# Hymba layer on 8 cores: all recurrence output jobs between the key and value pairs, the first score jobs alone, nine more ring slots after the last heavy pair

### What is the reference?

```python
def hybrid_layer(h, mem, ...):
    u = rmsnorm(h, pre_g)
    q_att, k_att, v_att, x_lru, q_mem, z_att, z_lru, z_mem = jnp.split(u @ w_in, idx, axis=-1)
    y_att = windowed_gqa_sink(rope(q_att), rope(k_att), v_att, sink)       # A: attention
    xc = centred_depthwise_conv(x_lru, conv_w, conv_b)                    # B: recurrence
    y_lru = rglru(xc, forward) + rglru(xc, backward)
    y_mem = memory_cross_attention(q_mem, mem, mem_g, w_mem_kv)            # C: memory
    y = concat([rmsnorm(y_att, g_att) * silu(z_att),
                rmsnorm(y_lru, g_lru) * silu(z_lru),
                rmsnorm(y_mem, g_mem) * silu(z_mem)])
    return h + rmsnorm(y @ w_out, post_g)

def memory_cross_attention(q, mem, mem_g, w_mem_kv):
    km, vm = split(rmsnorm(mem, mem_g) @ w_mem_kv)       # 256 memory tokens, 4 heads of 256
    p = softmax(einsum(q, km) * 256 ** -0.5)
    return einsum(p, vm)
```

### Which lines change?

`LIGHTS` now puts 3 light units before every heavy unit of the key block and the value block (96 light units there, 80 before), and the 16 more are recurrence output jobs 18 to 21. Blocks one and two stay as they are. The value block now starts at index 256 and the last heavy unit is index 319. Behind it the first eight score jobs (16 units) stand alone; from index 336 on the list is word for word that of before. Score jobs take turns on both light banks. Nine more ring slots (`LR_LAST`) may be used by units behind the last heavy one; they lie in memory that the last heavy unit frees: four in `x_hl` (`last_x`), three in the tokens' memory (`last_a`), two in the heavy ring's (`last_h`). Each waits on its first use for the last heavy unit to be done. `load_turn` of such units grows from 8 to 16 units ahead. `FIN_AT` moves from 20 to 7 behind `D_AT`.

```diff
-LIGHTS = ([3] * PAIRS, [7] * PAIRS, [2, 3] * (PAIRS // 2), [2, 3] * (PAIRS // 2))
-J_OL2, MK_FIRST = J_OL + 4, 8
+LIGHTS = ([3] * PAIRS, [7] * PAIRS, [3] * PAIRS, [3] * PAIRS)
+MK_FIRST = 8
...
-    lights = iter(first + whole(range(3, J_OL2)))
+    lights = iter(first + whole(range(3, J_MK)))
...
-    rec, att = iter(whole(range(J_OL2, J_MK))), iter(whole(range(J_OA, J_END)))
-    for unit in whole(range(J_MK, J_MV)):
-        order += [unit, next(rec if unit[1] < J_MK + MK_FIRST else att)]
+    att = iter(whole(range(J_OA, J_END)))
+    order += whole(range(J_MK, J_MK + MK_FIRST))
+    for unit in whole(range(J_MK + MK_FIRST, J_MV)):
+        order += [unit, next(att)]
...
-HR, LR, LR_MORE = 3, 7, 8
+HR, LR, LR_MORE, LR_LAST = 3, 7, 8, 9
...
+    if u > HEAVY_UNITS[-1]:
+        return u - min(LR + LR_LAST, SHORT_AHEAD + (u - HEAVY_UNITS[-1]) // 4)
...
+    last.update({s: heavy_end(H_V) for s in range(LR + LR_MORE, LR + LR_MORE + LR_LAST)})
...
-        s = min(range(LR + LR_MORE if u < C_AT else LR), key=lambda i: (last[i], i))
+        room = list(range(LR))
+        if u < C_AT:
+            room += range(LR, LR + LR_MORE)
+        if u > heavy_end(H_V):
+            room += range(LR + LR_MORE, LR + LR_MORE + LR_LAST)
+        s = min(room, key=lambda i: (last[i], i))
...
-FIN_AT = D_AT + 20
+FIN_AT = D_AT + 7
...
+        last_a = T("last_a", [P, 3, 2, BW])
...
+        last_h = T("last_h", [P, 2, 2, BW])
+        last_x = Region(hl_at, hl_end)("last_x", [P, 4, 2, BW])
+        raw_last = [t[:, i, :, :] for t, n in ((last_x, 4), (last_a, 3), (last_h, 2)) for i in range(n)]
...
-            if is_mk(j) or J_OL2 <= j < J_MK:
-                return L[0] if is_mk(j) else L[1]
+            if is_mk(j):
+                return L[(j - J_MK + 1) % 2]
```

More of the change, by code:

```diff
@@ L116, in order_of_units @@
     order += [next(att) for _ in range(OA_AT_GATE)]
-    assert not list(rec) and not list(att)
+    assert not list(att)
     return order + whole(range(J_OM, J_OA))
@@ L153, in ring_of_lights @@
     last = {s: -1 for s in range(LR + LR_MORE)}
+    last.update({s: heavy_end(H_V) for s in range(LR + LR_MORE, LR + LR_MORE + LR_LAST)})
     slots, before = [], []
-    for n, u in enumerate(LIGHT_UNITS):
-        s = min(range(LR + LR_MORE if u < C_AT else LR), key=lambda i: (last[i], i))
+    for u in LIGHT_UNITS:
+        room = list(range(LR))
[4 more added lines that the diff above has]
+        s = min(room, key=lambda i: (last[i], i))
         slots.append(s)
         before.append(last[s])
-        last[s] = n
+        last[s] = u
     return slots, before
-LIGHT_SLOT, LIGHT_BEFORE = ring_of_lights()
 def heavy_end(h):
     return UNIT_OF["H", h, PAIRS - 1]
+LIGHT_SLOT, LIGHT_BEFORE = ring_of_lights()
 def job_end(j):
@@ L252, in hymba @@
         h_end = R.now
+        hl_at = R.now
         x_hl = R("x_hl", [P, XR, 2, 2, SEQ], F32R)
+        hl_end = R.now
         par = R("par", [P, N_PAR])
@@ L349, in hymba @@
         raw_h_in = [sem(f"raw_h_in{s}") for s in range(HR)]
-        raw_l_in = [sem(f"raw_l_in{s}") for s in range(LR + LR_MORE)]
+        raw_l_in = [sem(f"raw_l_in{s}") for s in range(LR + LR_MORE + LR_LAST)]
         hi_ready, lo_ready, unit_done = sem("hi_ready"), sem("lo_ready"), sem("unit_done")
@@ L405, in raw_light @@
             s = LIGHT_SLOT[n]
-            return raw_l[:, s, :, :] if s < LR else raw_more[:, s - LR, :, :]
+            if s < LR + LR_MORE:
+                return raw_l[:, s, :, :] if s < LR else raw_more[:, s - LR, :, :]
+            return raw_last[s - LR - LR_MORE]
         def light_landing(n):
@@ L467, in hymba @@
             if j != J_OA - 1:
-                EVAC_LIGHT.setdefault(job_end(j) + (1 if j < 3 or J_OL2 <= j < J_MV else 2), []).append(j)
+                EVAC_LIGHT.setdefault(job_end(j) + (1 if j < 3 or is_mk(j) else 2), []).append(j)
         EVAC_HEAVY = {heavy_end(h) + (1 if h else 3): h for h in range(H_END)}
@@ L513, in load_light @@
                 if LIGHT_BEFORE[n] >= 0:
-                    sp.wait_ge(unit_done, LIGHT_UNITS[LIGHT_BEFORE[n]] + 1)
+                    sp.wait_ge(unit_done, LIGHT_BEFORE[n] + 1)
                 sp.dma_start(raw_light(n), light_source(j, p)).then_inc(raw_l_in[LIGHT_SLOT[n]], 16)
```

### What does the profiler show before the change?

The page is one execution under the profiler, slowest core; times in us unless marked ns, Lnnn a source line. Parts: engine busy times, 40 slices in busy tenths (PEclk is TensorE's granted clock), DMA queues, the critical chain, the costliest instruction groups (busy, mean ns, idle before and its releaser), DMA issues.

```text
span 892.5 us, 10334 instructions; the slowest of 8 cores (885.5 to 892.5 us)
## 1 busy us (share of the span) xinstructions
PE 831.7 (93%) x3936; PEld 461.6 (52%) x3936; DVE 354.0 (40%) x613; ACT 329.8 (37%) x534; POOL 96.4 (11%) x92
## 2 busy tenths in 40 slices
PE   3999999999999999999999999989899989999764
PEld 1665665545545545766666666644444445555110
DVE  1475243543535252547786654512111121112213
ACT  3545354270726341266757534422111021112111
POOL 0332321000000000001333540000000000000010
PEclk9999999999999999999999999989999999999998
DMA  8999999999999997899998998756999999998995
GB/s 279 339 317 340 319 338 318 330 311 329 325 333 330 328 317 238 259 333 330 306 304 267 299 279 262 232 180 201 316 345 319 338 324 338 323 337 283 323 338 206
DMA packets 75313, 270.71 MB, mean 303 GB/s; under 512 B 8384, under 2 KB 8960, under 8 KB 75008
## 3 DMA queue, kind: packets, MB, share of 16 engines
q1 hardware_dynamic: 73968, 267.80, 92.5%
q10 hardware_dynamic: 1296, 2.25, 0.8%
HBM read 268.96 MB, written 1.05 MB: 303 GB/s over the span
## 4 chain that ended last, share of the span: by engine, by line
PE 71%; DMA 17%; DVE 5%; ACT 4%; issue 2%; POOL 0%; SPq 0%; DVEq 0%; ACTq 0%; POOLq 0%
PE light L584 23%; DMA raw_l<-w_out 16%; PE heavy L603 11%; PE heavy L605 10%; PE heavy L604 10%; PE heavy L584 3%; PE side L634 3%; PE side L678 2%; PE side L710 2%; PE side L584 2%; DMA x_raw<-xT 1%; PE light L567 1%; DVE w_lo L1045 1%; PE side L668 1%; PE side L698 1%
## 5 line engine op out<-in xcount | busy, mean ns | idle before, releaser
L603 PE MATMUL heavy<-x_hl,w_hi 128*128 128x512 f32 (+1 forms) x512 | 188.8, 369 | 3.1 <-DVE w_lo L1045 3.0
L605 PE MATMUL heavy<-x_hl,w_lo 128*128 128x512 f32 (+1 forms) x512 | 179.8, 351 | 0.0
L604 PE MATMUL heavy<-x_hl,w_hi 128*128 128x512 f32 (+1 forms) x512 | 179.4, 350 | 0.0
L584 PE MATMUL light<-raw_l,xa 128*64 128x512 f32 x536 | 129.3, 609 | 14.2 <-ACT xa L805 14.2
L603 PEld LDWEIGHTS heavy<-x_hl,w_hi 128*128 128x128 f32 x512 | 96.5, 188 | 59.9 <-issue 39.9
L604 PEld LDWEIGHTS heavy<-x_hl,w_hi 128*128 128x128 f32 x512 | 96.9, 189 | 10.7 <-issue 1.2
L605 PEld LDWEIGHTS heavy<-x_hl,w_lo 128*128 128x128 f32 x512 | 96.6, 189 | 10.8
L1045 DVE TENSOR_TENSOR w_lo<-raw_h,w_hi 128x1024 fp32r<-128x1024 f32 x64 | 81.4, 1272 | 11.2 <-ACT w_hi L790 8.8
L1066 DVE TENSOR_TENSOR x_hl<-xa,x_hl 128x640 fp32r<-128x640 f32 x48 | 40.4, 841 | 107.8 <-ACT x_hl L811 57.9
L584 PE MATMUL heavy<-raw_l,y_pk_a 128*64 128x512 f32 x256 | 66.9, 616 | 8.1 <-DMA raw_l<-w_out 8.1
L584 PEld LDWEIGHTS light<-raw_l,xa 128*64 128x64 f32 x536 | 34.1, 137 | 77.7 <-issue 77.6
(11 more groups left out here) (236 smaller groups left out, 908.5 us busy)
## 6 DMA issues: line engine op xcount, KB each, us to landing
raw_l<-w_in SPq DMA_DIRECT2D x141, 512.0 KB, 9.7
raw_l<-w_out SPq DMA_DIRECT2D x128, 512.0 KB, 8.8
raw_more<-w_in SPq DMA_DIRECT2D x83, 512.0 KB, 11.3
raw_h<-w_in SPq DMA_DIRECT2D x64, 512.0 KB, 8.3
raw_l<-w_mk SPq DMA_DIRECT2D x32, 512.0 KB, 9.1
raw_l<-w_mv SPq DMA_DIRECT2D x32, 512.0 KB, 9.5
x_raw<-xT SPq DMA_DIRECT2D x16, 512.0 KB, 15.5
m_raw<-memT SPq DMA_DIRECT2D x8, 512.0 KB, 9.6
```

What stands on the lines that cost most here:

```text
L584: mm = pe.matmul(bank[kk * OWN:(kk + 1) * OWN, :], own, w[:, kk, :], start=start, stop=stop)
L603: pe.matmul(acc, wh, u_hi, start=start, stop=False)
L604: pe.matmul(acc, wh, u_lo, start=False, stop=False)
L605: mm = pe.matmul(acc, wl, u_hi, start=False, stop=stop)
```

### How fast was the old version?

| | |
|---|---|
| Median of 3 runs | 900.04 us (900.03 to 920.29) |
| Profiled execution, device time | 894.31 us |
| Its span on the slowest core (core 6) | 892.5 us; all cores 885.5 to 892.5 us |
| Read from HBM per core | 268.96 MB |
| PE busy | 831.7 us, 93% of the span |
| Mean granted TensorE clock of core 6 | 0.987 of 2.4 GHz |

### What did the forecast say?

PE bounds key and value blocks, transfers the rest after the last heavy unit. 598.2 + 2 + 2 + 247.9 + 2 + 10.9 = 863.0 us span, 864.8 profiled, 870 us as median (0.64% above); range 858 to 884.

### Faster or slower?

The edit saved 2.6% of the run time.

| | before | changed | predicted |
|---|---|---|---|
| time, us | 900.0 | 876.0 (876.02, 876.02, 877.54) | 870 (858 to 884) |
| ratio | | 0.9736 [0.9717, 0.9755] | 0.967 |
| profiled execution, us | 894.31 | 876.02 | 864.8 |
| its span, us | 892.5 | 874.2 | 863.0 |

The change makes the kernel 24 us faster, 30 were forecast.

What follows compares the result with a forecast made beforehand.

Steps and rivals of the forecast that it cites:

- PE paces the blocks, +14.6 us: Key and value blocks: 16 more light units at 0.91 us of PE each all count, +14.6 us.
- +2 for a starving key block: Key block: 116.2 us of transfers against 116.9 us of PE, a tie; +2 us taken, bounds 0 and +7.
- The chain through the keys' evacuation: Value block's first heavy matmul waits for the keys' evacuation on DVE behind the scans; 0 taken, 4 us as bound.
- Lost transfer time, 24.8 us: Behind the last heavy unit of the kernel before, 298.0 us passed for 273.2 us of transfers; 24.8 us lost.
- The ring just holds: At the eighth score job's end, 51.5 us behind the last heavy unit: loads at 353, ring allows 357, 6 us spare.
- PE's wait 1.5 us: Behind the last heavy unit, unit 322's wait for a bank shrinks from 3.35 us to 1.5 us.
- three signs that the prediction named for being wrong: Heavy units wait for w_lo in the key block; loads stop during the probabilities' product; saturated rate differs from 332 GB/s.
- 82.3 MB at 332 GB/s: Behind the last heavy unit, 153 units and 2 MB left to load take 247.9 us if DMA engines never run dry.
- Faster transfers from more loads in flight: Rival, behind the last heavy unit: 16 slots lift the rate above 332 GB/s; at 349, 858 us; chance 0.08.
- PE holding the ring back: Rival, behind the last heavy unit: lower clock and waits put PE behind, engines idle 8 us, 878 us; chance 0.11.
- Idle slots: Rival: new slots bring nothing, idle transfer time only moves behind PE's score work; 889 us, chance 0.07.
- Slower than before: Rival, both blocks: mixed loads at 230 GB/s give 928 us, slower than before from 255 GB/s; chance 0.04.

Runs made afterwards that it cites:

- e4: Changed kernel, but all 16 added light units go to the value block, key block back to 2 and 3 by turns; 0.9725 of the kernel before.
- e10: Changed kernel, but 3 and 4 light units by turns in the key block, 2 and 3 in the value block; 0.9696 of the kernel before.
- e6: Kernel before with its old unit order, plus the nine ring slots and the growing lead of loads; 0.9799 of the kernel before.
- e7: Changed kernel with three new ring slots in place of nine (10 in all); 0.9791 of the kernel before.
- e2: Changed kernel's unit order, but the light ring stays at 7 slots and 8 units ahead; 0.9853 of the kernel before.
- e8: Changed kernel with the two light banks of the score jobs swapped; 0.9743 of the kernel before.
- e12: Changed kernel reading the post gain as 2 rows, spread by four matmuls and four ACT copies, in place of 1 MB; 871.93 us, no ratio.

### Why was the prediction right, and what was mis-sized?

*PE paces the blocks, +14.6 us.* Right; `e4` shows the very number. *+2 for a starving key block:* 2.2 to 2.6 measured in the change. The tie was judged rightly (key block 316 GB/s, forecast 320; value block 282, forecast 285), but the price I put on tipping it was not: `e10` tips it and ends no later. The rows of the change show waits for `w_lo` in the key block, 3.1 us on weight loads (PEld) and 1.4 us on PE itself, and one of 1.4 us for `kT`. The chain through the keys' evacuation, for which I took 0 with a bound of 4, did not stop PE's first heavy matmul of the value block; the `kT` wait is a later step, the first attention scores waiting for the keys that POOL rotates, and the kernel before has 0.7 us of it. (In that paragraph of the prediction a heavy unit comes out at 3.7 us, not 3.6, and the chain 3.3 us late, not 4; the term stays 0.) That `e4` and `e10` shift those waits and end within a few us of the change fits a total that is set by bytes from the key block to the end; it is argued, not tested.

*Lost transfer time, 24.8 us, comes back through the slots.* Right: share 1.00 behind the last heavy unit, and `e6` alone takes 15 us out of that stretch. *The ring just holds.* Right in the change (unit 341 ended 52 us behind the last heavy unit, 51.5 were worked out), and `e7` shows how narrow it is, 7 us lost with six slots fewer, at the very place that was worked out. *With 7 slots the engines run dry:* right (`e2`, 12.4 us). *PE's wait 1.5 us:* 1.49; that it matters no more was shown by `e8`. Of the three signs that the prediction named for being wrong two came: heavy units wait for `w_lo` in the key block (PE 1.4 us, 0.7 before the change), and the saturated rate is not 332 GB/s. The loads did not stop during the probabilities' product.

*The mis-sized term is 82.3 MB at 332 GB/s.* On the slowest core the stretch took 862.8 - 603.6 = 259.2 us, and 251.9 (2 + 247.9 + 2) were forecast. The bytes were right: 84.22 less 1.05 MB of output is 83.2 MB, forecast with the 2 us under way 83.0. At the measured 327 GB/s they take 254.3 us, 3.8 more than at 332. The other 4.9 us, for which 2 were allowed, are mostly the drain: cut finely, the windows show a share of 0.89 from 855 us and of 0.06 from 860 us, though the final landing is at 862.8 us, which is 0.6 + 2.5 = 3.1 us idle:

```profile
855.00:860.00 5.00, 3.28 (x14) 0.59 (x12) 0.78 (x2) 0.73 (x2) 0.29 (x1) 1.00 0.89 325
860.00:865.00 5.00, 3.38 (x14) 0.59 (x12) 0.75 (x3) 1.24 (x4) 0.72 (x1) 1.00 0.06 23
```

So the span: start 3.2 us later (335.9 us for 332.7 on the slowest cores), blocks 0.2, behind 7.3, end 11.4 for 10.9, together 11.2 us above the sum of 863.0, and the last landing at 862.8 us where 852 was forecast. The step from 864.8 to 870 by the 0.64% between profile and median had taken in 5.2 us of that, since the profiled execution of before was one with a higher memory rate; the prediction did not know that this was what the step stood for, so that much of its nearness is luck. 6 us remain. One reason is that the step was too small for the new kernel: between its two profiles the kernel before has 295.9 and 297.1 us behind the last heavy unit, 1.2 us more at the lower rate, as part of that stretch waited for PE, while the changed kernel, full of transfers, pays by the sum above the whole 3.8. That is argued, from one pair of profiles of the kernel before and none of the changed one at 332 GB/s.

*The rivals.* Faster transfers from more loads in flight: no, 327 GB/s. The Trainium skill ("DMA: Bandwidth & Descriptors", Where 436 GB/s comes from) gives a core whose neighbour reads as well about 358 GB/s. Here the cores, reading all at once, have 326 or 327 GB/s each from 653 to 800 us at a DMA share of 0.99 or 1.00 with 16 slots, and the slowest had 332 and 327 with 7, so the measurement decides. PE holding the ring back: no, the granted clock stayed at 1.00 there, and in `e8`, where it fell, the time hardly changed. Idle slots: refuted by `e6`. Slower than before: the turning point of 255 GB/s was never near, the blocks ran at 282 to 316.

The lowest ratio is that of `e10_key34_val23`, 0.9696, with an interval that overlaps those of the change. `e12`'s saving touches other instructions, and the two were not run together.

### What carries over to other kernels?

Where a stage paced by PE hands over to one paced by transfers, look at the GB/s of the first tens of us behind the hand-over. Bytes that were not moved there are lost; here ring slots that depend on nothing PE still has to do brought them back, and a stop of PE of 3.35 us then cost about nothing. Moving a unit from the second stage into the first is worth its transfer time less its PE time, here 1.6 less 0.9 to 1.1 us, and no more. Before a sum is hung on a saturated rate, read it in two profiles: 332 or 327 GB/s was 3.8 us of the 7.3 by which the longest stage overran.

### What did the runs show that was not expected?

Deeper queues only made each load older. With 7 slots loads landed in 9.1 us at 332 GB/s, which is 3.0 MB in flight, some 6 loads; with 16 slots in 18.5 us at 327 GB/s, 6.0 MB, some 12. The rate didn't rise, so what the extra slots buy is cover for PE's pauses. Nor do the slots alone set how many loads are in flight: in `e12`, with 16 slots as well, the same loads landed in 11.8 us on the slowest core, some 7 in flight, at 326 GB/s and a share of 0.99 from 653 to 800 us. The drain at the end seems to grow with it, from a share of 0.98 in the last 54.6 us before the final landing to 0.95 in the last 62.8.

Two executions of one kernel differed by 5 GB/s on their slowest cores in both windows with full DMA engines (330 and 325, 332 and 327), and by 6 us in time.

Balance between two neighbouring stages was worth little: 8 units more or fewer in the key block moved the last heavy unit's end by 2.6 us at most (265.4 to 268.0 us after the start mark), and kernels with the same two blocks differ by as much as 1.8 us there (267.3 to 269.1).
